# Packing small TensorE matmuls into halves and quarters of the array in a hybrid attention layer

### What does this kernel compute?

```python
D_MODEL, SEQ, CHUNK, N_MEM = 2048, 1024, 64, 256
A_HEADS, A_KV_HEADS, A_HEAD_DIM = 16, 2, 64          # sliding window, chunks c-2..c
B_HEADS, B_HEAD_DIM, IDX_HEADS, IDX_DIM = 4, 128, 4, 64   # top 256 keys by index score
C_HEADS, C_HEAD_DIM = 4, 128                         # cross-attention into mem

hn = rms_norm(h, g_norm)
aq, ak, av, bq, bk, bv, iq, ik, iw, cq, gate = split(hn @ w_in)

# A: per chunk, 64 queries against 192 keys, one learned sink per head
logits = einsum('bcqgrd,bckgd->bcgrqk', qc, kb) * 64 ** -0.5 + rel_bias
m = maximum(max(logits), sink)
p = exp(logits - m)
oa = einsum('bcgrqk,bckgd->bcqgrd', p / (sum(p) + exp(sink - m)), vb)

# B: index scores, top 256 admissible keys, softmax over those
sc = relu(einsum('bqhd,bsd->bqhs', iq, ik) * 64 ** -0.5)
isc = einsum('bqh,bqhs->bqs', iw * 4 ** -0.5, sc)
_, idx = top_k(where(admissible, isc, -inf), 256)
ob = softmax(q . k[idx] * 128 ** -0.5 + rel_bias) @ v[idx]

# C: cross-attention into 256 memory rows
mk, mv = split(rms_norm(mem, g_mem) @ w_mem_kv)
oc = softmax(q . mk * 128 ** -0.5) @ mv

y = concat([oa, ob, oc]) * silu(gate)
out = rms_norm(h + y @ w_out, g_final)
```

### What does the change do?

Sliding logits are computed in row halves: the two heads of a pair sit on partitions 0 to 63 and 64 to 127, each multiplies 256 unpadded key columns and writes a bank of its own, and two pairs are done at one tick. The values of a pair go to the two column halves, with the values as the held operand and the probabilities as the moving one, so that the output comes out turned; the gates, scaled by GpSimd, are turned instead, two at a time, and VectorE multiplies the two. Squares of x are summed in four column quarters and the sums turned. Index scores use split operands: the high queries against the low keys, and a stacked product of 128 rows (high and low queries against the high keys, of which a copy is moved to partitions 64 to 127 by DMA). The first x and weight tiles are loaded and split in smaller parts, the first matmuls follow those parts, and the warming matmuls read a tile that VectorE clears. ScalarE issues TA and TB, TA from the selection stage on. One selection round moves from the selection stage to T_3B + 1. The last output tile is done in two column parts, and the last norm has fewer dependent steps.

```diff
-TA_AT = [[T_3B + 3] * SHIFTS, [T_3B + 4 + q // 4 for q in range(SHIFTS)]]
+TA_AT = [[T_3A + STEP * 8 + 4 * q + 2 for q in range(SHIFTS)], [T_3B + q // 2 for q in range(SHIFTS)]]
 MASK_AT = [T_3B + 1, T_3B + 3, T_3B + 6, T_3B + 10]
-TB_AT = [T_3B + 6 + q // 2 for q in range(SHIFTS)]
+TB_AT = [T_3B + 4 + q // 2 for q in range(SHIFTS)]
...
-            sp.dma_start(x_raw[:, 0, 0:512], xT[0, :, 0:512]).then_inc(s.x_loaded0, 16)
-            tile(0)
+            sp.dma_start(x_gained[:, 0:NGAIN + XQ], x_first).then_inc(s.x_first[0], 16)
+            w0 = w_stream[TILE_AT[0]:TILE_AT[1]].rearrange("(p w) -> p w", p=P)
+            sp.dma_start(raw_of(0, 256, 512), w0[:, 256:512]).then_inc(s.w_loaded[RAW_AT[0]], 16)
+            sp.dma_start(x_raw[:, 0, XQ:512], xT[0, :, XQ:512]).then_inc(s.x_first[1], 16)
...
+                for g in range(GOES):
+                    if n == A_G_AT[g]:
+
+                        heads = slice(4 * g, 4 * g + 4)
+                        if g == 0:
+                            pool.wait_ge(s.own_evac, 3)
+                        else:
+                            pool.wait_ge(s.g_turned, g)
+                        pool.wait_ge(s.a_rec, g + 1)
+                        shares = rec[:, heads].rearrange("p (c o) -> p c o", o=1).to_broadcast([P, 4, CHUNK])
+                        pool.tensor_tensor(chunks(y[:, :, :].rearrange("p a b -> p (a b)"), 4), chunks(gsc[:, 2 * P * g:2 * P * g + 2 * P], 4),
+                                           shares, ALU.mult).then_inc(s.g_made, 1)
+                    if n == A_Y_AT[g]:
+                        pool.wait_ge(s.y_high, 2 * g + 2)
+                        parts = [t[0][:, 2 * g:2 * g + 2, :].rearrange("p a b -> p (a b)") for t in (yT_lo, yT_hi)]
+                        pool.tensor_tensor(parts[0], yaT[:, :], parts[1].bitcast(F32), ALU.subtract).then_inc(s.y_low, 2)
...
+                for q in range(SHIFTS):
+                    for c in range(2):
+                        if n == TA_AT[c][q]:
+
+                            if c == 0 and q == 0:
+                                act.wait_ge(s.w_used, T_3A + STEP * KT // 2)
+                                act.wait_ge(s.va_stored, 16)
+                            rows = va_dram[8 * c:8 * c + 8, :, SHIFTS - 1 - q:SHIFTS - 1 - q + 256].rearrange("h r k -> r h k")
+                            act.dma_start(TA[q::SHIFTS, 8 * c:8 * c + 8, :], rows).then_inc(s.ta_loaded[c], 16)
...
+                    for f in range(2):
+                        cols = slice(512 * f, 512 * f + 512)
+                        act.wait_ge(s.ikT_ready, f + 1)
+                        act.activation(ikT_hi[0:CHUNK, cols], ikT[0:CHUNK, cols], ACT.Copy).then_inc(s.ikT_high, 1)
+                        act.wait_ge(s.ikT_high, f + 1)
+                        act.dma_start(ikT_hi[CHUNK:P, cols].bitcast(F32), ikT_hi[0:CHUNK, cols].bitcast(F32)).then_inc(s.ik_moved, 16)
...
+            iq_high, iq_mix = (t[:, :, :].rearrange("p h t -> p (h t)") for t in (iqT_hi, iqT_mix))
+            dve.tensor_tensor(iq_mix[CHUNK:P, :], bank[1][CHUNK:P, :], iq_high[CHUNK:P, :].bitcast(F32), ALU.subtract).then_inc(s.iqT_low, 1)
+            dve.tensor_copy(iq_mix[0:CHUNK, :], iq_high[0:CHUNK, :].bitcast(F32)).then_inc(s.iqT_low, 1)
...
+                    if n == A_P_AT[g]:
+                        dve.wait_ge(s.g_copied, g + 1)
+                        dve.wait_ge(s.a_out, g + 1)
+                        dve.tensor_tensor(yaT[:, :], bank[7][:, 0:2 * P], yaT[:, :], ALU.mult).then_inc(s.ya_made, 1)
...
+            dve.wait_ge(s.w_used, TICKS - 1)
+            dve.wait_ge(s.xres_loaded, 32)
+            dve.tensor_tensor(h_res[:, 1536:D], bank[3], h_res[:, 1536:D], ALU.add).then_inc(s.h_base, 1)
...
+                        pe.wait_ge(s.x_high, 1)
+                        pe.wait_ge(s.w_high_first, 1)
+                        first_heads((0, 1), 0, hi, x_hi, True)
+                        pe.wait_ge(s.x_low, 1)
+                        first_heads((0, 1), 0, hi, x_lo, False)
+                        pe.wait_ge(s.w_high, 1)
+                        first_heads((2, 3), 0, hi, x_hi, True)
+                        first_heads((2, 3), 0, hi, x_lo, False)
+                        pe.wait_ge(s.w_low_first, 1)
+                        first_heads((0, 1), 0, lo, x_hi, False)
+                        pe.wait_ge(s.w_low_dve, 1)
+                        first_heads((2, 3), 0, lo, x_hi, False)
+                        pe.wait_ge(s.x_low, 2)
+                        for h in range(BH):
+                            first_heads((h,), 1, hi, x_hi, False)
+                            first_heads((h,), 1, hi, x_lo, False)
+                            first_heads((h,), 1, lo, x_hi, False)
+                        continue
...
+                    for a, z, _, b in FINAL[EARLY:]:
+                        for i, (m, c, _) in enumerate(out_parts(n)):
+                            pe.wait_ge(s.y_low, m + 1)
+                            cols = slice(512 * i + a - c, 512 * i + z - c)
+                            last = three([bank[b][:, 0:z - a]], yT_hi[m // 8][:, m % 8, :], yT_lo[m // 8][:, m % 8, :],
+                                         [w_hi[:, n % NW, cols]], [w_lo[:, n % NW, cols]], i == 0, i == 1)
+                        if z < D:
+                            last.then_inc(s.last_done, 1)
...
                         y_turn(12 + 2 * c, 2)
-                for j in range(PAIRS):
-                    if n == A_V_AT[j]:
-                        pe.wait_ge(s.a_copied, j + 1)
-                        if j == 0:
+                for g in range(GOES):
+                    if n == A_V_AT[g]:
+                        pe.wait_ge(s.a_copied, 2 * g + 2)
+                        if g == 0:
                             pe.wait_ge(s.bqT_ready, 1)
                         else:
-                            pe.wait_ge(s.y_low, j)
-                        for e in range(2):
+                            pe.wait_ge(s.ya_made, g)
+                        values_of = slice(CHUNK * (g // 2), CHUNK * (g // 2) + CHUNK)
+                        for i in range(2):
                             for b in range(2):
-                                last = pe.matmul(bank[7][:, CHUNK * e:CHUNK * e + CHUNK], PT[:, j % 2, P * (2 * e + b):P * (2 * e + b) + P],
-                                                 av[:, b, CHUNK * (j // 4):CHUNK * (j // 4) + CHUNK], start=b == 0, stop=b == 1)
+                                for e in range(2):
+
+                                    last = pe.matmul(bank[7][CHUNK * e:CHUNK * e + CHUNK, P * i:P * i + P], av[:, b, values_of],
+                                                     PT[:, i, P * (2 * e + b):P * (2 * e + b) + P], start=b == 0, stop=b == 1)
                         last.then_inc(s.a_out, 1)
+                        pe.wait_ge(s.g_made, g + 1)
+                        turn(bank[7][:, 256:512], [y[:, i, :] for i in range(2)], s.g_turned)
...
-                        g, cols = j // 4, slice(P * (j % 4), P * (j % 4) + P)
-                        three([bank[4 + j % 2]], aqT_hi[g][:, cols], aqT_lo[g][:, cols], [kz_hi[g]], [kz_lo[g]], True, True)\
-                            .then_inc(s.a_logits, 1)
+                        g = j // 4
+                        rows = [slice(CHUNK * e, CHUNK * e + CHUNK) for e in range(2)]
+                        for i in range(2):
+                            q, dst = slice(P * (j % 4 + i), P * (j % 4 + i) + P), slice(256 * i, 256 * i + 256)
+                            for m, (queries, keys_of) in enumerate(((aqT_hi, kz_hi), (aqT_hi, kz_lo), (aqT_lo, kz_hi))):
+                                for e in range(2):
+
+                                    last = pe.matmul(bank[4 + e][:, dst], queries[g][rows[e], q], keys_of[g][rows[e], :],
+                                                     start=m == 0, stop=m == 2)
+                        last.then_inc(s.a_logits, 1)
...
-                    for b in range(NB):
-                        last = pe.matmul(bank[1][:, b:b + 1], xsq_sum[:, P * b:P * b + P], ones[:, :], start=True, stop=True)
+                    for c in range(4):
+                        last = pe.matmul(bank[1][32 * c:32 * c + 32, 0:256], ones[:, :], xsq_sum[:, 256 * c:256 * c + 256], start=True, stop=True)
...
+                    turn(bank[1][:, 256:512], [xs_rows[:, P * t:P * t + P] for t in range(2)], s.x_summed)
...
-                        for i in range(2):
-                            last = pe.matmul(bank[(2, 6)[h % 2] + i], iqT[:, h, :], ikT[:, 512 * i:512 * i + 512], start=True, stop=True)
+                        b, halves = (2, 6)[h % 2], (slice(0, 512), slice(512, SEQ))
+                        for f, cols in enumerate(halves):
+                            pe.matmul(bank[b + f], iqT_hi[:, h, :], ikT_lo[:, cols], start=True, stop=False)
+                        if h == 0:
+                            pe.wait_ge(s.iqT_low, 2)
+                            pe.wait_ge(s.ik_moved, 32)
```

(103 more changed lines are left out.)

342 lines of the change are left out of this document (208 added, 134 removed).

### Where does the old version spend its time?

One profiled execution on the slowest core, in us unless ns is written; L12 is line 12 of the kernel. 1 busy time (PEld: TensorE's weight loads), 2 busy tenths in 40 slices (PEclk: granted clock), 3 DMA queues, 4 the chain that ended last, 5 costly groups with the idle time before them and its releaser, 6 DMA issues.

```text
span 463.4 us, 6243 instructions; the slowest of 8 cores (457.9 to 463.6 us)
## 1 busy us (share of the span) xinstructions
PE 444.3 (96%) x2218; PEld 372.3 (80%) x2218; DVE 336.3 (73%) x640; ACT 270.5 (58%) x405; POOL 87.3 (19%) x44
## 2 busy tenths in 40 slices
PE   6999999999999999999999995999999999999993
PEld 5888888898877878888888874888799988888872
DVE  2597737172269999999999985446986565588894
ACT  4747756162266466566676665555955444577871
POOL 0000000007103556566555630000000000000000
PEclk8999999999999999999999999899999999999998
DMA  6667851532155999998799779919159534999922
GB/s 205 158 223 240 265 175 59 181 112 93 47 181 185 278 307 318 326 288 287 247 296 287 247 192 227 259 28 281 38 106 269 212 89 148 289 348 346 331 110 91
DMA packets 36475, 96.96 MB, mean 209 GB/s; under 512 B 4636, under 2 KB 6940, under 8 KB 36444
## 3 DMA queue, kind: packets, MB, share of 16 engines
q1 hardware_dynamic: 35580, 94.19, 65.8%
q10 hardware_dynamic: 864, 2.38, 1.9%
HBM read 94.97 MB, written 1.58 MB: 208 GB/s over the span
## 4 chain that ended last, share of the span: by engine, by line
PE 69%; DVE 13%; DMA 7%; issue 5%; ACT 4%; SPq 1%; DVEq 0%; ACTq 0%
PE bank L1245 18%; PE bank L1249 18%; PE bank L1247 18%; DMA w_raw<-w_stream 7%; DVE w_lo L920 7%; PE bank L1278 3%; DVE W L1019 3%; PE bank L1357 2%; ACT w_hi L639 2%; PE bank L1324 2%; PE bank L1326 2%; PE bank L1325 2%; PE bank L1405 2%; PE bank L1393 1%; DVE W L1007 1%
## 5 line engine op out<-in xcount | busy, mean ns | idle before, releaser
L639 ACT ACTIVATE w_hi<-w_raw 128x512 fp32r<-128x512 f32 (+2 forms) x125 | 102.0, 820 | 71.1 <-PE bank L1249 39.2
L920 DVE TENSOR_TENSOR w_lo<-w_raw,w_hi 128x512 fp32r<-128x512 f32 (+2 forms) x103 | 91.0, 894 | 41.8 <-ACT w_hi L639 41.6
L1245 PE MATMUL bank<-w_hi,hn_hi 128*128 128x512 f32 (+2 forms) x304 | 106.2, 383 | 0.9 <-DVE w_lo L920 0.8
L1249 PE MATMUL bank<-w_hi,hn_lo 128*128 128x512 f32 (+2 forms) x304 | 103.2, 374 | 0.0
L1247 PE MATMUL bank<-w_lo,hn_hi 128*128 128x512 f32 (+2 forms) x304 | 103.1, 373 | 0.0
L1245 PEld LDWEIGHTS bank<-w_hi,hn_hi 128*128 128x128 f32 x304 | 57.1, 189 | 12.8 <-DVE w_lo L920 2.0
L1247 PEld LDWEIGHTS bank<-w_lo,hn_hi 128*128 128x128 f32 x304 | 57.4, 189 | 11.0 <-issue 1.0
L1249 PEld LDWEIGHTS bank<-w_hi,hn_lo 128*128 128x128 f32 x304 | 57.3, 188 | 10.2
L600 POOL TENSOR_TENSOR w_lo<-w_raw,w_hi 128x1024 fp32r<-128x1024 f32 (+1 forms) x22 | 52.0, 2365 | 58.0 <-ACT w_hi L639 36.9
L1245 PE MATMUL bank<-hn_hi,w_hi 128*128 128x512 f32 x128 | 40.7, 394 | 2.5 <-DVE w_lo L920 2.5
L1249 PE MATMUL bank<-hn_hi,w_lo 128*128 128x512 f32 x128 | 40.8, 395 | 0.0
(11 more groups left out here) (196 smaller groups left out, 731.3 us busy)
## 6 DMA issues: line engine op xcount, KB each, us to landing
w_raw<-w_stream SPq DMA_DIRECT2D x57, 512.0 KB, 5.7
w_raw<-w_stream SPq DMA_DIRECT2D x65, 256.0 KB, 5.5
x_raw<-x_turned SPq DMA_DIRECT2D x15, 512.0 KB, 6.2
w_raw_own<-w_stream SPq DMA_DIRECT2D x14, 512.0 KB, 5.5
w_raw_out<-w_stream SPq DMA_DIRECT2D x12, 512.0 KB, 7.6
w_raw_early<-w_stream SPq DMA_DIRECT2D x9, 512.0 KB, 8.6
w_raw_early<-w_stream SPq DMA_DIRECT2D x16, 256.0 KB, 8.4
w_raw_idx<-w_stream SPq DMA_DIRECT2D x5, 512.0 KB, 5.8
```

The costliest lines, as they stand in the source:

```text
L639: act.activation(w_hi[:, n % NW, 0:w], raw, ACT.Copy).then_inc(s.w_high, 1)
L920: dve.tensor_tensor(dst, raw, hi.bitcast(F32), ALU.subtract).then_inc(s.w_low_dve, 1)
L1245: pe.matmul(d, hi, r, start=start, stop=False)
L1249: last = pe.matmul(d, lo, r, start=False, stop=stop)
```

### How fast was the old version?

| What | Value |
|---|---|
| Median of 3 runs | 466.36 us |
| Profiled execution: its span | 463.4 us (its own page), 457.9 to 463.6 us over the cores |
| TensorE (PE) busy | 444.3 us, 96% |
| Weight loads of TensorE (PEld) busy | 372.3 us, 80% |
| VectorE (DVE) busy | 336.3 us, 73% |
| ScalarE (ACT) busy | 270.5 us, 58% |
| GpSimd (POOL) busy | 87.3 us, 19% |
| DMA | 96.96 MB, mean 209 GB/s |
| Selection stage, 140 to 274 us: PE / DVE / ACT busy | 133.22 / 132.17 / 86.99 us of 134 |
| 284 to 290 us: PE busy | 1.99 us of 6 |
| 290 to 296 us: granted clock | 0.72 |
| Last TensorE matmul starts | 455.21 us |

### Did it help?

Run time went down by 4.0%.

The changed kernel takes 448.61 us (median of 6 runs, 447.52 to 450.03) where the kernel before takes 466.36 us beside it (median of 5): a ratio of 0.9603, 95% interval 0.9571 to 0.9636, so about 18 us or 4% less. Medians leave out executions in which some cores ran at a lowered clock; all six of the kernel with the first matmul held back did, so its time is not used and its trace is read on cores 0 to 5, which kept their clock.

The account below looks back on a forecast made before the run. TensorE was taken to bound the kernel, busy 444 of 463 us. Gains of 3.3 + 3 + 2.5 + 1.5 + 5 + 2.5 + 0.7 = 18.5 us, less 1.5 us for new waits, gave 449.4 us, range 444 to 456.5.

Parts of the forecast that it names:

- The bias loads: Before the first turn of sliding probabilities: issuing them a stage earlier on ScalarE's queue removes idle time and half-clock matmuls, 5 us.
- Sliding logits and values: Sliding attention: logits as row halves side by side save 2.5 us, values as column halves in pairs save 3 us.
- the milder way to miss: Sliding attention: the halves don't overlap, which costs 5.5 us of the gain and ends at 455 us.
- Index scores: Index scores on TensorE: 7.5 us would become 3.7 as sixteen 512-column matmuls, so about 3.3 us go.
- The start: Start of the kernel: smaller first loads bring the first matmul, at 9.73 us, forward by about 2.5 us.
- Squares, turns and the rest: TensorE's work: squares, gates turned in pairs and fewer key turns give about 1.5 us.
- The end: End of the kernel: the shorter end gives 0.7 us.
- The 1.5 us given back for new waits: Loss for new waits, with VectorE nearly full in the selection stage and ScalarE issuing 24 bias loads: 1.5 us.
- The rival that I had named: Selection stage: bias loads and ScalarE's issuing delay the weight split, TensorE starves some 20 us, time 469 us.

### Why was the prediction right, with terms that were off against each other?

The prediction was 449.4 us, and the kernel took 448.6 us. That it came within 1 us is in part luck: the moved bias loads gave 1.7 us more than forecast and the squares, turns and selection 0.9 us more, the packed sliding attention 2.0 us less. The main cause of the gain of 18 us is in the stage of sliding attention, which shrank from 67.2 to 57.0 us, and two thirds of that are not the packed matmuls but the bias loads. With these loads alone moved to ScalarE's queue and to earlier ticks, the old kernel went from 467.1 to 460.0 us and the stage from 67.2 to 60.5 us. In their burst they had held the queue that also issues the weight loads; weight tiles came late, and their splits stood ahead of the work on the first sliding logits in VectorE's program, so TensorE sat idle for 4.0 us and then ran at half clock for a while. The packed logits, values and gates took it from there to 57.0 us.

- **The bias loads: the mechanism was right, the size too small.** I read 4.0 us of idle time and some matmuls at half clock and took 5 us. It was 6.7 us in the stage. The slowest core shows 6.4 us: 4.0 us idle, 1.6 us at half clock behind that (nine steps from one matmul to the next took 3.64 us, at full clock 9 x 0.2275), and a wait of 0.8 us for the low queries (on other cores 0.4 to 2.9 us), which I did not count. 16 issues of 0.6 us stood on the queue of the weight loads, and with the burst put back into the new kernel it took some 9 us more. In the Trainium skill, "DMA: Bandwidth & Descriptors", under "Issuing engines are not separate DMA queues", loads issued by different engines share the same DMA engines and only issue time is saved; the trace agrees that the issues cost time on the queue, 0.6 us a piece, and here that is not small. No run shows how the 6.7 us divide into issue time and transfers that share the DMA engines.
- **The queue mattered, not only the time of issue.** I had put both into one term. The old kernel with the loads issued early but still by SyncE took 474.8 us, 7 us more than before: the first of them waited 10.3 us for a tile in use, with weight loads behind it. On the same ticks from ScalarE's queue it took 460.0 us.
- **Sliding logits and values: right mechanism, too large.** I took 2.5 and 3 us off; with the loads already moved, the stage gave 3.5 us (60.5 to 57.0). Logits went from 24 matmuls of 0.23 us, 5.5 us, to four groups of 0.91 us, 3.6 us: 1.8 us. Values went from eight groups of 0.81 us to four of 1.02 us: 6.5 to 4.1 us, 2.4 us. I had taken the halves as a factor of two, and for the values had used the busy time of 8.0 us, in which each record runs on past the start of the next, not the 6.5 us that the groups took. Of these 4.2 us some went back at the edges of the packed groups, for which I had no term: four turns take 0.53 us where packed logits follow (282.01 to 282.54 us) and 0.35 us where a full-array matmul follows (290.43 to 290.78 us). With both heads put on one half, the groups took 1.61 and 1.89 us and the kernel 454.6 us, so the overlap is real and is a factor of 1.8; I had named this case as the milder way to miss, at 455 us. In the Trainium skill, "TensorEngine Tiling (Array Packing)", under "Key Properties", tiles work in parallel and a change of the tiling mode drains the array. The trace agrees with both: beside the factor of 1.8, the first logit matmul starts 0.32 us after its forerunner (268.76 to 269.08 us), where its like are 0.23 us apart. That the change of mode alone costs this was not isolated.
- **Index scores: 3.3 us predicted, 2.9 us measured** over their stage. One head went from 1.71 to 0.92 us; the first head waited 0.3 us for the copy of the high keys, and here too I had started from busy time, 7.5 us for 6.8. From 7.5 and 3.7 us, 3.8 us would have followed and not 3.3, so the term came close with two errors against each other.
- **The start: 2.5 us predicted, 2.3 us measured** on the mean of the cores. The row that I read was the slowest core's, where the first matmul came 4.2 us earlier (9.73 to 5.58 us); on the others it was 1.0 to 3.3 us. The estimate fell right because I had discounted it. With the first matmul held back until all parts were split, it came 1.2 us later.
- **Squares, turns and the rest: 1.5 us predicted.** 0.8 us came between the sum of the squares and the index keys, and 1.6 us in the selection stage, where a round of VectorE's selection had moved out, which was in no term of mine, and half of the key turns fell away (0.79 to 0.36 us). The gates' turns are in the 3.5 us above.
- **The end: 0.7 us predicted, 0.6 us there but hidden.** The norm's steps are shorter: the scaling of the output begins 2.4 us after the last matmul starts instead of 3.0 us, on every core in all five traces with this end. The two profiled executions show nothing of it, 8.9 us from the last high-by-high output product to the end of the span in both, because what follows the start of the scaling took 6.2 us on the mean instead of 5.5 us. That is scatter and no cost of the fifth store: other kernels with the same end took 5.5 us, and the old kernel with the loads on ScalarE's queue 6.1 us.
- **The 1.5 us given back for new waits: the amount fits, the reason was wrong.** No new wait of size came; VectorE and ScalarE kept up. What was lost is some 0.8 us in the output stage, whose matmuls became slower one by one: 0.2325 us apart instead of 0.2275 us in the stretches read.

The rival that I had named, TensorE starving in the full selection stage, did not come. I had put it down to full engines and ScalarE's issuing. The old kernel with early loads on SyncE's queue did starve there, at 474.8 us, but by another way: a load waiting at the head of the queue of the weight loads. From ScalarE's queue the first load went out at 212.9 us without a wait.

### What carries over to other kernels?

Look at who else uses a queue before asking how many bytes move: a burst of small strided loads ahead of the weight loads cost 6.7 us here, nearly twice the 3.5 us that the packing gained in the same stage, and a wait on that queue, issued early, cost as much again. Two heads of 64 rows or 64 columns on the two halves of the array give about 1.8, not 2, and entering such a group costs 0.1 to 0.2 us, so price them by the distance between records, and never by busy time. When a stage has a load problem, mend that first: with the burst in place the packed stage took 65.2 us instead of 67.2, without it 57.0 instead of 60.5, so the packing was worth 2.0 us there and 3.5 us here.

### What did the runs show of the hardware?

The order of issue did not matter for the halves: alternating them and issuing three matmuls of one head before three of the other took 0.91 us for twelve logit matmuls in both cases, and the kernel 448.6 and 448.8 us. Longer blocks were not tried.

The output matmuls are some 0.005 us further apart in the changed kernel. The 20 steps between these two rows take 4.65 us, or 0.2325 us each; in the kernel before, 20 such steps take 4.55 us (448.62 to 453.17 us). From the timeline of TensorE of the changed kernel:

```profile
427.65 0.40 PE L1383 MATMUL bank<-w_lo,yT_hi 128*128 128x512 f32 x1
...
432.30 0.40 PE L1381 MATMUL bank<-w_hi,yT_hi 128*128 128x512 f32 x1
```

The output stage takes 47.2 us instead of 46.2 us on all cores, in every run of the changed kernel and its variants; 0.2 us of that is only the landmark, since the last tile is now done in two parts and its last high-by-high product starts 0.24 us ahead of the last matmul instead of 0.46 us. The index keys show nearly the same (0.233 us for 0.227 us), and both read their held operand from the region that the change moved by 128 bytes, to put the gains ahead of x. Matmuls with another held operand also show such stretches (276.97 to 279.06 us in the changed kernel, nine steps of 0.232 us). Whether the shift is the cause was not tried.
